# Delta rule scan: a chunk's steps in another order, and the four chains started 1 and 5 rounds apart

## The chip, the cores and the metric

The kernel runs on 1 core of one Trainium2 chip. The metric is the device time of one execution in microseconds (us), as the median of several executions.

## The reference, cut to what matters

The kernel computes a whole two-block model (Hyena, gated linear attention, gated delta rule, attention, MLP). The change touches only the gated delta rule of the first block, for 4 heads of width 96, over 1024 + 256 tokens, forward and backward:

```python
def step(s, xs):                                  # one chunk; here 10 chunks of 128 tokens, per direction
    gcum = jnp.cumsum(gc, axis=-1)
    diff = gcum[..., :, None] - gcum[..., None, :]
    kb = kc * bc[..., None]
    a = -jnp.einsum('bhid,bhjd->bhij', kb, kc) * jnp.exp(jnp.where(strict, diff, -jnp.inf))
    sol = lax.linalg.triangular_solve(eye - a, rhs, left_side=True, lower=True, unit_diagonal=True)
    w, u = sol[..., :dk], sol[..., dk:]
    v_new = u - w @ s                             # needs the state s of the chunk before
    attn = jnp.einsum('bhid,bhjd->bhij', qc, kc) * jnp.exp(jnp.where(incl, diff, -jnp.inf))
    o = (qc * jnp.exp(gcum)[..., None]) @ s + attn @ v_new
    s_new = jnp.exp(g_last)[..., None] * s + jnp.einsum('bhjd,bhje->bhde', kc * jnp.exp(g_last - gcum)[..., None], v_new)
```

Everything but `v_new`, `o` and `s_new` can be computed for a chunk before the state of the chunk before it is known. The two context chunks (256 tokens) come first and have no `o`.

## The kernel before, in words

The program is a list of stages; each engine gets its instructions of all stages in one fixed order, and waits on semaphores where it needs another engine's result. `GdnScan` is the stage of the delta rule. Before it comes `GdnProj`, behind it `GlaProj`, whose loads start in the scan's tail: SP loads four weight blocks after the last but one chunks, and POOL loads back `hT` in halves, the first halves after `X` of the last chunk of both directions (line 2205), the next after their last matmuls.

Inside the scan there are four chains, one for each direction `d` (0, 1) and parity `q` (0, 1) of the place of a chunk in its direction's order (`GDN_ORDER`, line 1216: context chunks at places 0 and 1, then eight chunks). A chain has its own tiles (`DT`, `LT`, `A`, `XF`, `qe`, `X`, `vn`, `C`, `XT`, `M1`) and two PSUM banks, 4d+2q and 4d+2q+1, used in turns; opening a bank waits until what last used it is free. Below, A is the chain (d 0, q 0), B (1, 0), C (0, 1) and D (1, 1).

`chains` (line 1616) gives the order of every engine but SP. It goes round by round: in a round it takes the next step of `rest` (5 gate projections and 8 transposes of q, in banks 6 and 7, which are D's too) and then the next step of A, B, C and D. A step is what stands between two `yield`s, and each engine's class (`GdnTensor`, `GdnScalar`, `GdnVector`, `GdnPool`) says what that engine does in it. `late(run, k)` holds a chain back by k rounds: A 0, B 5, C 10, D 15.

The steps of a chunk:
- `decay`: DVE adds and cuts the differences of the decays in `DT` (4 instructions, L1962), whose rows SP has loaded (`pairs` in `sync`, L1677 and L1678).
- `triangle`: PE computes `k k^T` (L1797, L1799), ACT takes the exponentials of `DT` (L1901, L1904), and DVE multiplies both into `LT` (L1970, L1972).
- `first`: DVE makes the first inverse of 2x2 blocks (L1979) and turns it into `X` (L1982), from `C`, which POOL has made of `LT` (`pairs_of_two`, L2062).
- `left` and `right`, n 1 to 6: the inverse is doubled in size six times. PE multiplies (L1815, L1831; for n 6 L1812, L1828), DVE masks or subtracts and turns (L1990, L2004, L2011); for n 6 ACT does it (L1912, L1926), and POOL makes `kd` in `X`'s place (L2081). In left 3 ACT takes the exponential of `qe`, in left 5 POOL multiplies q into it.
- `queries`: PE computes `k q^T` (L1840), DVE multiplies the decays into it (L2019, L2020). Only for the eight chunks behind the context.
- `old`: PE multiplies k and the state (L1851), DVE completes the right side (L2029).
- `new`: PE solves (L1864), ACT copies (L1933).
- `state`: PE computes the state's update (L1876) and the output (L1887, L1889); DVE updates the state (L2038, L2041) and adds the output (L2047), or ACT copies it (L1941).

A chunk takes 18 rounds (17 for a context chunk): first; left 1, right 1; left 2, right 2; queries; left 3 to right 6; triangle of the chain's next chunk; old; new; state. `decay` of the next chunk stands in the round of left 5; POOL's `pairs_of_two` of the next chunk in the round of old.

Of the kernel before, what the change touches and what calls it, by code (L numbers as in the profile page):

```python
# [1585 lines left out]
class GdnScan(Stage):  # L1586
# [29 lines left out]
    def chains(self, make, rest=()):  # L1616

        st, rest = [0, 0], iter(rest)

        def run(d, q):  # L1620
            s = make(d, q)
            s.decay(q)
            yield
            s.triangle(q)
            yield
            for place in range(q, 10, 2):
                more = place + 2 < 10
                s.first(place)
                yield
                for n in range(1, 7):  # L1630
                    s.left(place, n)
                    if n == 5 and more:
                        s.decay(place + 2)
                    yield
                    s.right(place, n)
                    yield
                    if n == 2 and GDN_ORDER[d][place] < 8:
                        s.queries(place)
                        yield
                if more:  # L1640
                    s.triangle(place + 2)
                yield
                while st[d] < place:
                    yield
                s.old(place)
                yield
                s.new(place)
                yield
                s.state(place)
                st[d] = place + 1  # L1650
                yield

        interleave([rest] + [late(run(d, q), 10 * q + 5 * d) for q in range(2) for d in range(2)])

    def rest(self, gate, normal):

# [82 lines left out]
class GdnSteps:  # L1739
# [17 lines left out]
        pass  # L1757

    def triangle(self, place):
        pass  # L1760

    def first(self, place):
# [130 lines left out]
class GdnScalar(GdnSteps):  # L1893
# [1 line left out]
        super().__init__(stage, e, d, q)  # L1895
        self.S = stage.sig("scalar")

    def triangle(self, place):
        e, S, d, c, DT = self.e, self.S, self.d, self.chunk(place), self.ch["DT"]
        e.wait_ge(*self.at(*self.key("DT", d, c)))  # L1900
        e.activation(DT[:, 0:256], DT[:, 0:256], ACT.Exp).then_inc(S.sem, S.up())  # L1901
        for h in range(4):
            x = DT[self.J, 256 + 64 * h:320 + 64 * h]
            e.activation(x, x, ACT.Exp, bias=self.m.ngc[self.J, c, 4 * d + h:4 * d + h + 1]).then_inc(  # L1904
                S.sem, S.up(self.key("decay", d, c)))
# [144 lines left out]
class GdnPool(GdnSteps):  # L2050
# [30 lines left out]
            e.tensor_tensor(h4(self.ch["X"], 96), h4(m.ktm[:, c, :], 96), bc(m.kdE[:, c, 4 * d:4 * d + 4], 96),  # L2081
                            ALU.mult).then_inc(G.sem, G.up(self.key("kd", d, c)))

    def old(self, place):
        if place + 2 < 10:
            self.pairs_of_two(place + 2)


class HeadOut(Stage):
# [3183 lines left out]
```

## Time and profile before

| | us |
|---|---|
| median of 3 runs (3770.93 to 3776.23) | 3774.03 |
| profiled execution, its own time | 3778.23 |
| its span on the core | 3776.4 |
| PE busy in the span | 3650.1 (97%) |
| DVE busy | 1730.8 (46%) |
| ACT busy | 955.7 (25%) |
| POOL busy | 608.9 (16%) |
| first instruction in the order of `chains` on PE to the last (274.24 to 563.10) | 288.9 |

The span is what the trace covers. PE is the matmul engine, DVE the vector engine, ACT the scalar engine, POOL GpSimd, SP the queue that issues most DMAs. The program writes an fp32 matmul once, the trace lists it twice, so that eight matmuls stand as x16. Matmuls overlap with the next: what a group costs PE is best read from its start to the start of the next group.

### The profile page before, as it was taken

To read this page: it belongs to the slowest core of one execution; us is meant where nothing else is said; L and a number is where in the kernel's file an instruction comes from. 1 tells how busy PE (TensorE), PEld (TensorE's weight loads), DVE (VectorE), ACT (ScalarE), POOL (GpSimd) and SP (SyncE) were. 2 spreads that over 40 slices of the span, in tenths; PEclk is the share of its full clock that TensorE was granted. 3 is DMA by queue.
4 is the path that set the end of the run, shared out by engine and by line. 5 is a ranking of instruction groups with operands and counts; after the bars stand their busy time and mean duration, and the time that the engine had idled before them with its cause. 6 is when DMAs were issued, how large, how long until landed. Compare 5 with 4: busy or idle time off the path is not lost.

```text
span 3776.4 us, 48772 instructions
## 1 busy us (share of the span) xinstructions
PE 3650.1 (97%) x19588; PEld 2297.1 (61%) x19588; DVE 1730.8 (46%) x3843; ACT 955.7 (25%) x1766; POOL 608.9 (16%) x550
## 2 busy tenths in 40 slices
PE   6999999989999999999999999999999999999998
PEld 3578875854485444444444578876664558876654
DVE  3877763364361333333334745522541374523531
ACT  5223323122000300000004413312551321312531
POOL 4001210140001322222213302211001101211001
PEclk8999989999999999999999999999999999999999
DMA  6301121272462111111111312310011402310021
GB/s 204 135 10 30 34 74 59 71 250 81 157 210 101 55 45 45 45 45 45 45 36 34 146 54 71 89 60 23 1 57 34 169 24 84 95 60 23 1 84 45
DMA packets 195726, 276.56 MB, mean 73 GB/s; under 512 B 27469, under 2 KB 133560, under 8 KB 194864
## 3 DMA queue, kind: packets, MB, share of 16 engines
q1 hardware_dynamic: 181856, 205.18, 17.3%
q0 software_dynamic: 13648, 68.26, 4.8%
q8 instruction: 158, 2.59, 0.3%
q14 instruction: 64, 0.52, 0.0%
HBM read 238.60 MB, written 34.81 MB: 72 GB/s over the span
## 4 chain that ended last, share of the span: by engine, by line
PE 87%; DVE 7%; issue 2%; ACT 2%; DMA 1%; POOL 0%; POOLq 0%; DVEq 0%; SPq 0%; ACTq 0%
PE ps L3296 18%; PE ps L3167 9%; PE ps L1038 9%; PE ps L4258 7%; PE ps L1060 6%; PE ps L4551 4%; PE ps L4728 3%; PE ps L2926 3%; PE ps L1125 2%; PE ps L4208 2%; PE ps L4785 2%; PE ps L4768 2%; PE ps L3364 1%; DVE big L1207 1%; PE ps L4243 1%
## 5 line engine op out<-in xcount | busy, mean ns | idle before, releaser
L3296 PE MATMUL ps<-big 128*128 128x512 f32 x1624 | 697.1, 592 | 0.0
L3296 PEld LDWEIGHTS ps<-big 128*128 128x128 f32 x1624 | 308.6, 190 | 388.4 <-issue 385.3
L1038 PE MATMUL ps<-big 128*128 128x512 f32 (+1 forms) x1056 | 403.5, 542 | 0.0
L3167 PE MATMUL ps<-big 128*128 128x512 f32 (+1 forms) x896 | 359.3, 562 | 3.0 <-DVE big L4915 2.0
L1038 PEld LDWEIGHTS ps<-big 128*128 128x128 f32 x1056 | 200.1, 191 | 197.1 <-issue 190.7
L3167 PEld LDWEIGHTS ps<-big 128*128 128x128 f32 x896 | 169.6, 190 | 187.7 <-issue 180.8
L3489 DVE SCALAR_TENSOR_TENSOR big<-ps,big 128x512 f32<-128x512 f32 x212 | 159.2, 751 | 242.7 <-PE ps L3296 208.7
L4258 PE MATMUL ps<-big 128*128 128x256 f32 x1152 | 252.6, 379 | 0.0
L4258 PEld LDWEIGHTS ps<-big 128*128 128x128 f32 x1152 | 217.2, 190 | 29.3 <-issue 0.7
L1060 PE MATMUL ps<-big 128*128 128x256 f32 (+1 forms) x1344 | 229.0, 332 | 0.0
L1060 PEld LDWEIGHTS ps<-big 128*128 128x128 f32 x1344 | 208.0, 191 | 22.2 <-ACT big L2340 2.5
L3188 DVE SCALAR_TENSOR_TENSOR big<-ps,big 128x512 f32<-128x512 f32 (+1 forms) x56 | 39.8, 713 | 311.8 <-PE ps L3167 294.6
L728 POOL TENSOR_TENSOR big<-big 128x512 f32<-128x512 f32 (+1 forms) x90 | 109.5, 1221 | 439.0 <-ACT big L718 437.0
L1207 DVE SCALAR_TENSOR_TENSOR big<-big 128x1024 f32<-128x1024 f32 x130 | 168.8, 1298 | 4.6
L718 ACT ACTIVATE big<-big 128x512 f32<-128x512 f32 (+1 forms) x120 | 68.6, 595 | 391.9 <-DVE big L3188 310.3
L4551 PE MATMUL ps<-big 128*128 128x512 f32 (+1 forms) x416 | 158.5, 543 | 1.9 <-DVE big L4442 1.9
L4879 DVE CUSTOM_DVE_ANT_0 big<-ps,big 128x512 f32<-128x512 f32 (+2 forms) x144 | 96.0, 704 | 133.9 <-PE ps L4756 129.3
L4728 PE MATMUL ps<-big 128*128 128x256 f32 x576 | 132.5, 383 | 0.0
L1125 PE MATMUL ps<-big 128*128 128x512 f32 (+1 forms) x320 | 126.7, 552 | 3.0 <-ACT big L1185 2.0
L3479 DVE TENSOR_TENSOR big<-big,ps 128x512 f32<-128x512 f32 x45 | 30.8, 684 | 213.6 <-PE ps L3296 213.6
L4551 PEld LDWEIGHTS ps<-big 128*128 128x128 f32 x416 | 78.9, 190 | 80.8 <-issue 76.1
L4728 PEld LDWEIGHTS ps<-big 128*128 128x128 f32 x576 | 106.5, 190 | 27.0 <-DVE big L4883 9.7
(506 smaller groups left out, 5309.5 us busy)
## 6 DMA issues: line engine op xcount, KB each, us to landing
big<-in_w_mlp SPq DMA_DIRECT2D x32, 1024.0 KB, 5.2
big<-in_w_in SPq DMA_DIRECT2D x29, 1024.0 KB, 5.4
big<-in_w_mod SPq DMA_DIRECT2D x24, 1024.0 KB, 7.9
big<-in_w_ada SPq DMA_DIRECT2D x24, 1024.0 KB, 7.0
big<-us_scratch SPq DMA_DIRECT2D x72, 256.0 KB, 4.5
hs_scratch<-big POOLq DMA_DIRECT2D x3, 5120.0 KB, 17.9
big<-c_dft SPq DMA_DIRECT2D x12, 1024.0 KB, 5.5
xs_scratch<-big POOLq DMA_DIRECT2D x16, 640.0 KB, 3.4
```

The source lines that it names most:

```text
L728: e.tensor_tensor(self.acc[i], self.acc[i], self.sq[q % len(self.sq)][:, 0:n], ALU.add).then_inc(G.sem, G.up(("added", self.tag, q), ("sum ...
L1038: t = e.matmul(b[:, 0:n], wv[:, k, 128 * m:128 * m + 128], K.hT[:, k, t0:t0 + n], start=(k == 0), stop=(k == 7))
L1060: t = e.matmul(b[:, 0:nn], K.hT[:, k, 128 * i:128 * i + 128], wv[:, k, 0:nn], start=(k == 0), stop=(k == 7))
L1125: t = e.matmul(b[:, 0:n], wv[:, k, 128 * m:128 * m + 128], K.hT[:, k, t0:t0 + n], start=(k == 0), stop=(k == 7))
L1207: e.scalar_tensor_tensor(dlat, zlat[:, :, tap:tap + c.seg], c.wcol(m, tap), dlat, ALU.mult, ALU.add).then_inc(V.sem, V.up((self.tag, c.wha ...
L2926: x = e.matmul(b[:, 0:ncol], v[:, t, 128 * k:128 * k + 128], src[:, 4 * half + t, :], start=(t == 0), stop=(t == 3))
L3167: t = e.matmul(b[:, 0:n], wv[:, k, c:c + 128], cat[:, k, t0:t0 + n], start=(k == 0), stop=(k == 7))
L3296: t = e.matmul(z, w[:, k, c], y, start=(first and k == 0), stop=(k == nk - 1), skip_group_check=not first)
L3489: e.scalar_tensor_tensor(x, self.bank(u)[:, :], self.gcol[:, c:c + 1], x, ALU.mult, ALU.add).then_inc(V.sem, V.up(*keys))
L4258: x = e.matmul(b[:, 256 * q:256 * q + 256], m.hT[:, k, 128 * t:128 * t + 128], wv[:, k, :], start=(k == 0), stop=(k == 7))
L4551: t = e.matmul(b[:, 0:n], wv[:, k, c:c + 128], K.hT[:, k, t0:t0 + n], start=(k == 0), stop=(k == 7))
L4728: t = e.matmul(b[:, 0:256], wv[:, k, 128 * (j % 2):128 * (j % 2) + 128], K.hT[:, k, 256 * p:256 * p + 256], start=(k == 0), stop=(k == 7))
```

## The change

It reorders the steps of a chunk and changes how far apart the chains start; no instruction is added or left out. `queries` goes into the round of `first`; `decay` of the next chunk into the round of `old`, and ACT's exponentials of it (which stood under `triangle`) with it; `triangle` of the next chunk into the round of `new`, ahead of it; POOL's `pairs_of_two` into the round of `state`. A chunk then takes 16 rounds. B starts 1 round behind A, C 5, D 6.

```diff
             for place in range(q, 10, 2):
                 more = place + 2 < 10
                 s.first(place)
+                if GDN_ORDER[d][place] < 8:
+                    s.queries(place)
                 yield
                 for n in range(1, 7):
                     s.left(place, n)
-                    if n == 5 and more:
-                        s.decay(place + 2)
                     yield
                     s.right(place, n)
                     yield
-                    if n == 2 and GDN_ORDER[d][place] < 8:
-                        s.queries(place)
-                        yield
+                while st[d] < place:
+                    yield
+                if more:
+                    s.decay(place + 2)
+                s.old(place)
+                yield
                 if more:
                     s.triangle(place + 2)
-                yield
-                while st[d] < place:
-                    yield
-                s.old(place)
-                yield
                 s.new(place)
                 yield
                 s.state(place)
                 st[d] = place + 1
+                if more:
+                    s.pairs(place + 2)
                 yield

-        interleave([rest] + [late(run(d, q), 10 * q + 5 * d) for q in range(2) for d in range(2)])
+        interleave([rest] + [late(run(d, q), 5 * q + d) for q in range(2) for d in range(2)])
...
 class GdnScalar(GdnSteps):
-    def triangle(self, place):
+    def decay(self, place):
         e, S, d, c, DT = self.e, self.S, self.d, self.chunk(place), self.ch["DT"]
         e.wait_ge(*self.at(*self.key("DT", d, c)))
...
 class GdnPool(GdnSteps):
-    def old(self, place):
-        if place + 2 < 10:
-            self.pairs_of_two(place + 2)
+    def pairs(self, place):
+        self.pairs_of_two(place)
```

## Rows read from the trace of the kernel before

**Rows 1.** The page, its second part: busy tenths and granted clock in 40 slices.

```profile
PE   6999999989999999999999999999999999999998
...
PEclk8999989999999999999999999999999999999999
```

**Rows 2.** Stretches: length, PE, PEld, DVE, ACT, POOL busy (x instructions), clock, DMA share, GB/s.

```profile
274.24:300.00 25.76, 24.39 (x388) 21.86 (x388) 12.34 (x38) 8.65 (x24) 1.44 (x2) 1.00 0.14 33
300.00:318.80 18.80, 16.20 (x384) 14.74 (x383) 17.44 (x56) 9.41 (x30) 3.83 (x5) 0.99 0.14 34
318.80:335.00 16.20, 16.20 (x255) 15.16 (x255) 10.30 (x32) 1.33 (x4) 1.55 (x2) 0.59 0.03 7
335.00:367.80 32.80, 28.23 (x661) 25.84 (x661) 27.94 (x87) 11.04 (x31) 6.25 (x7) 1.00 0.12 31
367.80:420.85 53.05, 49.22 (x1121) 45.18 (x1121) 41.75 (x129) 17.90 (x48) 11.12 (x12) 1.00 0.13 33
...
540.30:563.10 22.80, 18.77 (x242) 16.68 (x241) 6.92 (x20) 4.15 (x10) 1.56 (x2) 0.58 0.69 221
sum 288.86, PE 264.50 PEld 241.48 DVE 208.87 ACT 87.67 POOL 50.55; mean PE 29.39 PEld 26.83 DVE 23.21 ACT 9.74 POOL 5.62
```

**Rows 3.** Waits of PE's weight loads, 367 to 527 us: total, times, longest.

```profile
PEld ps L1815 <- DVE big L1982: 10.4, 12, 1.3
```

**Rows 4.** Timeline, 419 to 433 us: start, us, engine, line, operation, tiles [idle before].

```profile
419.57 0.45 DVE L1982 STREAM_TRANSPOSE big<-big 128x256 f32<-128x256 f32 x1
...
420.17 0.68 PE L1815 MATMUL ps<-big 64*64 64x64 f32 x16 [1.20 <-DVE big L1982]
...
420.78 0.92 PE L1876 MATMUL ps<-big 128*96 128x96 f32 x8
...
421.63 0.39 PE L1887 MATMUL ps<-big 128*64 128x96 f32 x4
...
423.11 0.50 PE L1812 MATMUL ps<-big 64*64 64x64 f32 x5
...
427.25 0.69 PE L1797 MATMUL ps<-big 96*64 96x64 f32 x16
...
428.33 1.59 PE L1831 MATMUL ps<-big 64*64 64x32 f32 x48
...
429.85 0.88 PE L1851 MATMUL ps<-big 96*64 96x96 f32 x16
...
430.66 0.68 PE L1815 MATMUL ps<-big 64*64 64x64 f32 x16
...
431.27 1.16 PE L1840 MATMUL ps<-big 96*128 96x128 f32 x8
...
432.36 0.68 PE L1815 MATMUL ps<-big 64*64 64x64 f32 x16
```

**Rows 5.** Groups of DVE's instructions by line, 285 to 565 us.

```profile
L1990 DVE TENSOR_TENSOR big<-ps,big 128x256 f32<-128x256 f32 x99 | 39.5, 414 | 6.5 <-PE ps L1815 5.5
L2011 DVE STREAM_TRANSPOSE big<-big 128x256 f32<-128x256 f32 x80 | 35.6, 445 | 2.7
L2004 DVE TENSOR_TENSOR big<-big,ps 128x128 f32<-128x128 f32 x100 | 27.0, 270 | 10.6 <-PE ps L1831 9.7
```

**Rows 6.** Head: last gate projection (PE), the row load behind it (SP), landing of L1678.

```profile
283.47 2.05 PE L1562 MATMUL ps<-big 128*128 128x128 f32 x16
...
285.55 1.23 SPq L1677 DMA_DIRECT2D big<-us_scratch  x2
...
DMA to landing us min/median/max: 2.7/2.9/3.9
```

**Rows 7.** Tail: first weight block (SP), first halves of `hT` (POOL); KB and us to landing.

```profile
540.46 0.40 SPq L190 DMA_DIRECT2D big<-in_p_gla_a  x1
...
556.85 1.56 POOL L2205 DMA_DIRECT2D big<-hs_scratch  x2 [17.34 <-ACT big L1926]
...
big<-in_p_gla_k SPq DMA_DIRECT2D x1, 1024.0 KB, 6.5
...
big<-in_w_in SPq DMA_DIRECT2D x1, 1024.0 KB, 11.8
```

More of the change, by code:

```diff
@@ L1759, in triangle @@
     def triangle(self, place):
+        pass
+    def pairs(self, place):
         pass
@@ L2082, in right, with pairs @@
                             ALU.mult).then_inc(G.sem, G.up(self.key("kd", d, c)))
-    def old(self, place):
-        if place + 2 < 10:
-            self.pairs_of_two(place + 2)
+    def pairs(self, place):
+        self.pairs_of_two(place)
 class HeadOut(Stage):
```

## Prediction, made before the changed kernel was run

> **What bounds the kernel now.** First the page: PE is busy in 9 tenths of nearly every slice and its clock is granted in full but for a tenth here and there [rows 1]. So a gain must come out of PE's idle time or out of time at half clock, in the stretch that the change touches. That stretch I cut by the view of windows [rows 2]: from 274.24 to 563.10 us the scan takes 288.9 us. The reader should compare length and PE busy of each stretch: 25.76-24.39 = 1.4 us idle, 18.80-16.20 = 2.6, none, 32.80-28.23 = 4.6, in the tail 22.80-18.77 = 4.0; the sum row has 288.86-264.50 = 24.4 in all, so 24.4-12.6 = 11.8 us lie in 367.8 to 540.3.
>
> A full period (18 rounds, 4 chunks, 367.8 to 420.85) takes 53.05 us: PE busy 49.2, DVE 41.75 (79%). That is a PE-bound loop with a hole of 3.8 us. The waits name the hole: in 367 to 527 us the weight loads of L1815 wait for DVE's L1982 12 times, 10.4 us of the 11 us or so idle there [rows 3]. This is left 1 of a chunk, waiting for the first X. The timeline shows one [rows 4]: L1982 starts at 419.57 and takes 0.45, and left 1 stands at 420.17 behind 1.20 us of nothing. Why: state of the same chain is only three other chains' steps ahead, DVE must still update the state and then do first, and PE has no step of this chain in the round of first.
>
> Half clock: at 318.8 to 335 the mean is 0.59 and in the tail 0.58 [rows 2], so PE is at 1.2 instead of 2.4 GHz for most of both. At full clock a period runs 1121 listed matmuls in 49.2 us, 43.9 ns each. By that the 255 of 318.8 to 335 are worth 11.2 us (5.0 lost), the 242 of the tail 10.6 (22.80-10.6 = 12.2 lost, clock and idling together). Floor of the scan: 264.5 - 5.0 - (18.8-10.6) = 251.3 us; above it lie 37.6: head and first cycle to 367.8 13.6 (8.6 idle + 5.0 clock), middle 11.8, tail 12.2.
>
> **The change, part by part.** Rounds: before, a chain needs 2 + 17 + 4x18 = 91 and the last starts 15 late: 106. After: 2 + 5x16 = 82, and 6: 88. That is no 17% of time, since PE's work stays; what counts is how rounds are filled.
>
> *Prices of steps*, from start to start on PE [rows 4]: left or right 0.61 alone (430.66 to 431.27), but three in a row 428.33 to 429.85, 0.51 each, mean taken 0.54; old 0.81 (429.85), new the same by its equal shape; queries 1.09; triangle 1.08; update of the state 0.85, output 1.48; left 6 and right 6 about 0.4, half a step's matmuls. Sum of a chunk: 5.4+0.8+0.81+0.81+1.09+1.08+0.85+1.48 = 12.3, four make 49.3, which agrees with the 49.2 of the window. DVE: left 0.41, right 0.27+0.45 = 0.72 [rows 5]; 41.75/4 = 10.4 a chunk in all, of which 10 steps take 5x0.41+5x0.70 = 5.6; the other 4.9 are decay and old about 1.0 each, triangle 0.8, first 0.8, queries and state about 1.2 each (by shape, from the same kinds of instruction, with overlap).
>
> *Queries beside first.* PE now has 1.09 us of this chain's own work between state and left 1, where it waited 10.4/12 = 0.87 on average, 1.2 at most. On DVE first stands ahead of the queries' products, so X is not delayed. The holes go, except where DVE is late: I take 0 to 0.3 each. If the cover fails, the 0.87 stay.
>
> *Triangle in the round of new.* PE does 1.08 us of k k^T before it needs DVE's old, so new's wait is covered better than before. What is queued behind DVE's decay: old's products (1.0 later), and behind ACT's exponentials (5 instructions) another chain's right 6 copy, which is needed two rounds later. SP's row load is issued after the products of the queries, now 13 rounds ahead of decay: its 2.9 us [rows 6] are hidden. POOL makes C in the round of state, behind at most one product with qe; state's 2.3 us on PE cover it. The load of qe is issued after state and used in left 3: six rounds instead of seven, hidden.
>
> *Offsets.* With A at round r, B is r-1, C r-5, D r-6. Adding the prices round by round, PE needs 2.2 us in a round of four plain steps, and up to 5.3 where a state and a triangle with new meet; DVE 2.1 to 4.4. Most rounds have PE above DVE; the exceptions are the two behind the first of C and D (DVE 3.4 against PE 2.7) and at old of C and of B (3.0 against 2.3). DVE falls about 1 us behind and PE waits for it in the plain rounds. I take 1.3 us idle a period, between 0.3 (no wait) and 3.8 (the old hole comes back elsewhere). The stretch of 367.8 to 540.3 is 3.25 periods: 11.8 falls to 4.2, **-7.6** (ends: -10.8 and 0).
>
> *Tail.* Before, D runs alone at the end and C and D for five rounds ahead of that. After, the last state of B is five rounds before the end, and C and D have left: right 5, four n-6 steps, two old, two new, two outputs: 0.54+1.6+1.62+1.62+2.96 = 8.3 us at full clock. The two chains can't fill the rounds, so I expect half clock again: 15 us, 7 lost. 12.2 falls to 7, **-5** (ends: -9.5, with full clock and D's path alone; 0 if idling grows to what is there now). A rule of the Trainium skill, "Trainium Kernel Development and Optimization", section Key Constraints, says that DMAs from SP, ACT and POOL share the same 16 engines. The trace agrees: the DMA share in the tail is 0.69 at 221 GB/s, with both sources at work [rows 2, 7]. This matters for the third rival.
>
> *Head.* B now starts at once. But C's rows are loaded only after the last gate projection. In before that started at 283.47, took 2.05, SP issued at 285.55 and the third load lands 1.3+2.9 us later [rows 6]. C's decay used to come six rounds later; now it is in the next round, and DVE waits in order for about 2 us, with A's and B's steps behind it; then D's rows. Worse, D shares banks 6 and 7 with the transposes of `rest`. Before, D began in round 15, after the 13 rounds of `rest`; now its triangle (round 7) takes bank 6, and the next transpose waits until DVE has made D's LT: decay, five exponentials, products, 3.5 to 4 us during which PE is held, with A, B and C behind it. Idle in the head: 4.0 now (to 318.8), about 5.5 after; the 4.6 idle of 335 to 367.8 (holes of the same kind) fall to 2. Half clock stays at 5.0. 13.6 becomes 12.5, **-1** (ends: -7, no hole and no half clock; +7, a second half-clock stretch as long as the one seen and 2 us more idle).
>
> On the clock: it fell at 318.8 although PE was busy in 86% of the 18.8 us before. "TensorE: Matmul & The Clock Gate", Part 1 of the Trainium skill, says that half rate is the default and activity lifts it. By that rule the hole of D would bring the fall about 20 us earlier and cost what it costs now, 5.0; without the rule the head would be 5 better. No other term hangs on it.
>
> *Sum:* -7.6 -5 -1 = -13.6 us. The profiled execution took 3778.2 (span 3776.4 and 1.8 around it) and would take 3764.6. It stands 4.2 above the median of the runs, so against that: 3774.0 - 13.6 = 3760.4. Outside the scan nothing changes but the moment it begins.
>
> **Rivals.** Within 0.2% (7.5 us) of 3774.0 I call it the same, about what a measurement of this kernel can tell from none.
>
> 1. *DVE takes the hole over.* At 79% busy and in fixed order, DVE lags behind each pile of first, queries and old, and PE waits as much as now. For: DVE above PE in five rounds of sixteen. Against: the sum over a period is 41.75 against 49.2. Then the middle gives 0 to 3, the tail 5, the head 0: -6.5, 3767.5.
>
> 2. *Slower: both directions do their heavy steps in neighbouring rounds.* The place is the rounds from old to queries of A with B and of C with D. If DVE is empty while PE runs a state (2.3 us) and PE empty while DVE works off what follows, each of the two piles in a period costs about 4 us instead of the 1.9 of today: 8 a period for 3.8, +4.2x3.25 = +13.7 in the middle, +3 in the first cycle, tail -5, head -1: about +11, 3785. It decides from 3.8 + 6/3.25 = 5.6 us idle a period. For: offset 1 puts them next to each other, where 5 kept them apart. Against: while A is in state, C and D have plain steps.
>
> 3. *The tail waits for DMA.* Four weight blocks, the larger ones of 1 MB, start after the last but one chunks, from 540.46 on, 22.6 us before the end; now it is some 15. The last of them took 11.8 to land, k's 6.5, and the first halves of hT, which GlaProj needs first, are issued at 556.85, 6.3 before the end [rows 7]. The two met no more in before; now they do, some 5 MB in the 15 us, where 221 GB/s move 3.3 MB. With the share at 0.69 there is room for half of the rest, and some 3 us of the tail's 5 are lost: 3763.4. It is inside my range.
>
> 4. *The clock stays up.* Denser rounds in head or tail, no half clock in one of them: 5 to 10 more: 3752.
>
> That the order isn't what it says can be excluded: it is a fixed list.
>
> **How the numbers follow.** Main case with the third 0.52, its own range 3753 to 3767; first rival 0.21; second 0.10; fourth 0.17. Faster by over 0.2% (below 3766.5): 0.50 of the main case, 0.17 of the fourth, 0.03 of the first: 0.70; same (the rest of the first, 0.01 to 0.02 of the others) 0.19; slower (above 3781.6) 0.11. The range that leaves out two in ten: 3748 to 3773; the slow case lies outside, with the extreme of the fourth.
>
> **What would show it.** Right: the waits of L1815 for L1982 nearly gone in the middle; S updates (L1876) of one chain about 50.5 us apart instead of 53.1; the scan about 275 us long; C, D ending one round apart. In the head a wait of 3 to 4 us on PE before a transpose (L1576), ended by DVE L1970 or L1972. Wrong: PE's waits move to DVE L2011, L1990 or L2029 with 3 us or more a period (first rival), or over 5.6 (second); a wait for hs_scratch or weights at the start of GlaProj above the 0.8 of today (third); a clock below 1.00 in the middle would overturn the sum.

## The result, and the profile after

The changed kernel takes 3745.65 us (median of 4, 3741.8 to 3748.65), the kernel before 3775.13 beside it: ratio 0.9923, 95% interval 0.9910 to 0.9936, that is 24 to 34 us less, 29.5 by the medians. Forecast were 13.6 less, with 3748 as the low end.

The page of the changed kernel, its span, PE busy and granted clock in 40 slices:

```profile
span 3746.8 us, 48772 instructions
...
PE   6999999999999999999999999999999999999998
...
PEclk8999999999999999999999999999999999999999
```

The span fell from 3776.4 to 3746.8. By the page alone nothing else shows: as in [rows 1] PE is busy nearly everywhere. The scan has to be cut again, by the same marks as [rows 2] (length; PE, PEld, DVE, ACT, POOL busy; clock; DMA share; GB/s):

```profile
275.01:300.00 24.99, 21.55 (x336) 19.63 (x336) 13.78 (x45) 8.61 (x28) 2.90 (x4) 0.99 0.18 41
300.00:308.00 8.00, 8.00 (x186) 7.26 (x184) 5.61 (x16) 1.78 (x3) 0.00 (x0) 0.83 0.13 29
...
340.00:369.10 29.10, 25.84 (x642) 24.60 (x638) 25.59 (x72) 7.99 (x21) 7.66 (x8) 0.94 0.11 30
369.10:416.20 47.10, 46.65 (x1124) 44.20 (x1120) 43.62 (x129) 18.05 (x48) 11.22 (x13) 1.00 0.14 37
...
463.30:510.25 46.95, 46.06 (x1100) 43.54 (x1096) 43.50 (x130) 14.79 (x39) 11.20 (x12) 1.00 0.07 20
...
516.66:530.40 13.74, 11.76 (x178) 10.89 (x176) 4.61 (x14) 4.15 (x10) 1.56 (x2) 0.75 0.94 306
sum 255.39, PE 244.41 PEld 229.55 DVE 213.09 ACT 88.18 POOL 51.90; mean PE 27.16 PEld 25.51 DVE 23.68 ACT 9.80 POOL 5.77
```

The reader should compare with [rows 2]:
- The whole: 255.4 us for 288.9, so 33.5 less. PE busy is 244.4 for 264.5 (20.1 less), idle 11.0 for 24.4 (13.4 less).
- A full period, 369.10 to 416.20: 47.10 us for 53.05. Idle 0.45 for 3.8, and PE busy 46.65 for 49.22 with the same matmuls. DVE now is busy 43.6 of 47.1 (93%).
- The clock is 1.00 in the periods. The stretch from 300 holds some 3 us at half, and that from 340 (0.94) another 3.5, at 357 to 361, where before 16.2 us ran at 0.59.
- The tail from B's last output is 13.7 us for 22.8, at a clock of 0.75 for 0.58.

An estimate from these columns (one minus the clock, times PE busy, stretch by stretch) puts the time lost to half clock at 14.7 us before and 6.1 now. So the 33.5 are 13.4 of idle time, some 9 of half clock, and some 11 by which PE is busy for less time at full clock with the same work.

By position: from A's state update at place 2 to the one at place 8 (three periods) 141.2 us for 158.5, 17.3 less; from there to the end 20.1 for 36.9, 16.7 less; up to there 94.1 for 93.6. The head is no shorter, but C and D are further on when it ends: 1896 listed matmuls have run in it for 1681 before. The 215 more are worth 9.4 us at the 43.9 ns of the prediction, and by that estimate the head gave some 9 us and the tail some 7, though by position all of it shows in the tail.

The waits of PE's weight loads, first in the head (275 to 367), then over two periods (369 to 463):

```profile
PEld ps L1576 <- DVE big L1975: 3.1, 1, 3.1
```

```profile
PEld ps L1834 <- DVE big L1993: 1.1, 2, 0.5
```

The first is the hole behind D's triangle: a transpose of q waits 3.1 us for bank 6, until DVE has made D's LT. In the second 1.1 us in 94 is all that PE waits for: two right steps, for what DVE makes of the left product. The hole of [rows 3] is gone; left 1 no longer waits for the first X.

The timeline of PE in the middle (start, us, engine, line, tiles):

```profile
430.89 0.69 PE L1800 MATMUL ps<-big 96*64 96x64 f32 x16
...
431.87 0.83 PE L1867 MATMUL ps<-big 128*64 128x96 f32 x15
...
432.47 0.89 PE L1854 MATMUL ps<-big 96*64 96x96 f32 x16
...
433.29 0.65 PE L1834 MATMUL ps<-big 64*64 64x32 f32 x16
...
433.78 0.66 PE L1818 MATMUL ps<-big 64*64 64x64 f32 x16
...
434.37 0.92 PE L1879 MATMUL ps<-big 128*96 128x96 f32 x8
```

Triangle, new and old stand in a row here. New (L1867) starts at 431.87 and B's old (L1854) at 432.47: 0.60 us between them, part of new having run beside the end of the triangle. The plain steps behind go 433.29, 433.78, 434.37: 0.49 and 0.59. In [rows 4] the same triangle takes 1.08, an old 0.81 (0.82 here), a plain step 0.61. Triangle and new together take 1.58 here (430.89 to 432.47), where their prices in the prediction add up to 1.89.

The end of the scan: POOL's first halves of hT, the start of GlaProj, the last weight block's landing:

```profile
522.12 1.56 POOL L2207 DMA_DIRECT2D big<-hs_scratch  x2 [14.08 <-ACT big L1929]
...
531.59 1.94 PE L2261 MATMUL ps<-big 128*64 128x512 f32 x8 [1.19 <-DMA big<-hs_scratch]
...
big<-in_w_in SPq DMA_DIRECT2D x1, 1024.0 KB, 21.0
```

GlaProj waits 1.19 us for hT, and the fourth weight block takes 21.0 us to land for the 11.8 of [rows 7]. With the scan starting 0.8 later and this wait, 31.7 of the 33.5 us are left at GlaProj's first matmul (531.59 for 563.25), and 29.6 in the span.

### The profile page after: what moved, and what is told of

Read it like the earlier page. It is cut to its first block, busy times and chain, and to the rows that moved or that the text cites. A ratio compares the mean times of both kernels' runs of the same rounds, so it can differ in the third digit from the quotient of the medians.

```text
span 3746.8 us, 48772 instructions
## 1 busy us (share of the span) xinstructions
PE 3635.7 (97%) x19588; PEld 2287.4 (61%) x19588; DVE 1734.3 (46%) x3843; ACT 956.4 (26%) x1766; POOL 610.2 (16%) x550
## 4 chain that ended last, share of the span: by engine, by line
PE 88%; DVE 6%; issue 2%; ACT 2%; DMA 1%; POOL 0%; POOLq 0%; DVEq 0%; SPq 0%; ACTq 0%
PE ps L3298 19%; PE ps L3169 9%; PE ps L1038 9%; PE ps L4260 7%; PE ps L1060 6%; PE ps L4553 4%; PE ps L4730 3%; PE ps L2928 3%; PE ps L1125 2%; PE ps L4210 2%; PE ps L4787 2%; PE ps L4770 2%; PE ps L3366 1%; PE ps L1818 1%; DVE big L1207 1%
```

## The experiments

Two readings turn up in nearly all of them: the length of a full period (4 chunks, from A's state update to its next) with its PE busy, and the clock in it. Times are medians beside the kernel before on the same chip; "us less" is the ratio of the runs times 3775. A trace is one execution of several, and half clock differs between executions of one kernel: the kernel before ran 3769.7 to 3782.0 us at mean clocks of 0.992 to 0.987 over the span, e13's 3759.8 to 3783.0 at 0.990 to 0.983.

**e1, only the offsets.**

```diff
(kernel before)
-        interleave([rest] + [late(run(d, q), 10 * q + 5 * d) for q in range(2) for d in range(2)])
+        interleave([rest] + [late(run(d, q), 5 * q + d) for q in range(2) for d in range(2)])
```

> The list of 18 rounds of the kernel before, with the chains started 0, 1, 5 and 6 rounds late. In the changed kernel a period of 4 chunks takes 47.1 us, of which PE is busy 46.6; before it took 53.05 and 49.2. So PE's work itself got cheaper by 2.6 us, which the prediction had held fixed. Theory S (shapes): a step on taller tiles (96 or 128 rows: triangle, old, new, state, queries) costs some 0.1 us at each side where it meets a step on 64x64 tiles, and the change lets such steps stand side by side. In a period there are 20 such blocks before, 10 after; here 14. S expects PE busy about 47.9 a period, idle about 2 (the wait of left 1 is covered for A and C by the next chain's state, not for B and D), and with the short head and tail about 3753 us. Theory W (waits): PE's steps are shorter only because their waits are over when they are reached, and it is the list that does that: PE busy about 49, the hole of left 1 stays at 3 to 3.5 a period, 3764 us from head and tail alone.

3770.8, ratio 0.9985 (0.9975 to 0.9996): 6 us less, by the medians 4. Two periods:

```profile
373.16:425.62 52.46, 49.53 (x1123) 46.41 (x1121) 43.76 (x129) 18.25 (x48) 11.23 (x12) 0.97 0.13 34
425.62:481.30 55.68, 53.18 (x1123) 49.59 (x1120) 43.41 (x129) 18.25 (x48) 11.21 (x12) 0.91 0.12 31
```

The period hardly shrinks (52.5, then 55.7), and the clock is down to 0.97 and 0.91. Both theories missed: the hole of left 1 nearly went (its wait for L1982 is 0.6 us), but 2.9 and 2.5 us of idle time a period stayed for 3.8, and the clock took its share. (Its order has 13 blocks of tall steps, and the kernel before 17, not the 14 and 20 of the expectation.)

**e2, only the list.** The changed kernel with the old offsets.

```diff
-        interleave([rest] + [late(run(d, q), 5 * q + d) for q in range(2) for d in range(2)])
+        interleave([rest] + [late(run(d, q), 10 * q + 5 * d) for q in range(2) for d in range(2)])
```

> The changed list of 16 rounds, with the chains started 0, 5, 10 and 15 rounds late as before. Then D stands one step ahead of A, and directly before it in PE's order. Blocks of tall tiles in a period: 12. Theory S expects PE busy about 47.4 a period and idle about 1, so a period of 48.4, but the long tail of the kernel before (12 us over its work) and its late start of D: about 3755 us. If the offsets did all of it (PE's work and the tail), the period would stay above 52 and the time at 3770.

3774.3, ratio 1.0000 (0.9990 to 1.0009): nothing. Two periods:

```profile
376.27:426.71 50.44, 47.44 (x1124) 44.17 (x1120) 42.17 (x129) 17.67 (x48) 11.27 (x12) 1.00 0.14 35
426.71:482.13 55.42, 51.51 (x1124) 48.01 (x1121) 43.98 (x130) 18.08 (x49) 11.08 (x12) 0.91 0.12 31
```

The first, at full clock, is 50.4 us, with PE busy 47.4 as expected but 3.0 idle; the second, with the clock at 0.91, is 55.4. So neither half of the change brings what both bring together, and between these two periods, one at full clock and one at 0.91, lie 5.0 us.

**e3, another order in the round.** The changed kernel, its chains in the order A, C, B, D:

```diff
-        interleave([rest] + [late(run(d, q), 5 * q + d) for q in range(2) for d in range(2)])
+        interleave([rest] + [late(run(d, q), 5 * q + d) for d in range(2) for q in range(2)])
```

> The changed kernel, but inside a round the chains come in the order A, C, B, D: the same steps in the same rounds with the same lateness, only that a step of C, which is on 64x64 tiles when A and B are in their heavy steps, stands between A and B. Blocks of tall tiles in a period: 16 instead of 10. Theory S expects PE busy 47.8 to 48.2 a period instead of 46.6, and 3751 to 3753 us. Theory W (early waits) expects 46.6 and 3746, since no wait comes closer.

3753.7, ratio 0.9941 (0.9926 to 0.9956), 22 us less: 8 of the 29.5 are gone. The period:

```profile
366.65:415.95 49.30, 48.77 (x1125) 45.04 (x1121) 42.97 (x129) 18.13 (x48) 11.24 (x13) 1.00 0.13 35
...
381.67 0.69 PE L1800 MATMUL ps<-big 96*64 96x64 f32 x16
...
382.72 0.88 PE L1867 MATMUL ps<-big 128*64 128x96 f32 x16
...
383.53 0.66 PE L1834 MATMUL ps<-big 64*64 64x32 f32 x16
```

PE busy 48.8 for 46.65, idle 0.5 as in the changed kernel, clock full. The same steps are in the same rounds; only their neighbours differ. What PE is busy with thus costs 2.1 us more a period when the tall steps of A and B don't touch. The last three lines show it on two steps in which nothing waits: from the triangle's start to that of the right behind new it is 1.86 us; in the changed kernel, to that of the old behind new, 1.58. This part of the theory held, a little above its range. About 5 of the 8 us are in the scan; hT is waited for 2.3 us behind it, and GlaProj's first matmuls then run at half clock.

**e4, queries in a round of their own again.** The changed kernel with

```diff
                 s.first(place)
-                if GDN_ORDER[d][place] < 8:
-                    s.queries(place)
                 yield
...
                     yield
+                    if n == 2 and GDN_ORDER[d][place] < 8:
+                        s.queries(place)
+                        yield
```

> The changed kernel with queries in a round of their own behind right 2 again, 17 rounds a chunk behind the context. The prediction's step says that queries beside first fill the hole before left 1: here it should come back for the chains whose left 1 has only plain steps ahead (B and D), about 1 us each, 2 to 3 us idle a period more, and 0.4 us of PE work more by S: about 3756 us. Rival: the other direction's state covers the hole with offset 1 already, and the time stays at 3746 to 3748.

3756.6, ratio 0.9951 (0.9936 to 0.9965), 18 us less than before and 11 more than the changed kernel. A period, and the wait that came back:

```profile
367.98:416.99 49.01, 47.83 (x1124) 44.70 (x1120) 43.66 (x129) 18.13 (x48) 11.18 (x13) 1.00 0.13 36
...
PEld ps L1819 <- DVE big L1986: 1.6, 4, 0.5
```

The wait of left 1 (L1819 here) for the first X (L1986) is back, four times in two periods, but with 1.6 us in all, 0.8 a period. The rest of the 1.9 us by which a period is longer is mostly PE busy, 47.8 for 46.65. Not all of the 11 us are in the scan, which is only 2.5 longer: at GlaProj's start PE waits 4.8 us for hT instead of 1.2, and the first eight listed matmuls take 3.6 us instead of 1.9.

**e5, both directions in the same round.**

```diff
-        interleave([rest] + [late(run(d, q), 5 * q + d) for q in range(2) for d in range(2)])
+        interleave([rest] + [late(run(d, q), 5 * q + 0 * d) for q in range(2) for d in range(2)])
```

> The changed kernel with B in the same round as A and D in that of C (chains 0, 0, 5 and 5 rounds late), so that both directions do each step one right behind the other. Blocks of steps on tall tiles in a period of 4 chunks, counted from the order: 17 before, 10 in the changed kernel, 8 here (16 in order A C B D, 12 with the list only). PE busy was 49.2, 46.65, 48.7 and 47.4 us: a straight line of 0.36 us a block. Theory S (shapes) expects 45.9 a period here and, with DVE at 43.6 us of work, idle of 0.5 to 2: 3740 to 3746 us. If the line is an accident and each pair's hand-over matters instead, PE busy stays at 46.6 and waits for DVE rise, since the same chain order leaves one step less between state and left 1: 3748 to 3752.

3780.6, ratio 1.0014 (1.0005 to 1.0023): 5 us slower than before. Two periods:

```profile
379.84:430.97 51.13, 46.81 (x1125) 43.85 (x1121) 42.42 (x128) 18.24 (x48) 11.25 (x13) 1.00 0.13 34
430.97:484.16 53.19, 49.51 (x1125) 46.85 (x1121) 43.07 (x129) 18.24 (x48) 11.50 (x13) 0.94 0.12 33
```

The straight line of 0.36 us a block is refuted: 8 blocks, and PE busy 46.8, not 45.9. Idle is 4.3 a period, and the clock falls. Counted from the order, a left stands right behind another chain's left 12 times in a period, and a right behind a right 12 times; in the changed kernel 3 and 3, in the kernel before 9 and 9 (left 6 and right 6 left out). That is where the theory of e12 came from.

**e6, no transpose in the round behind D's triangle.** The changed kernel, with

```diff
         for t in range(8):
+            if t == 3:
+                yield
+                yield
             normal("q", t)
             yield
```

> The changed kernel, but the list of the gate projections and transposes of q rests for two rounds behind its third transpose, so that no transpose asks for bank 6 in the round behind D's triangle. In the changed kernel PE stands still for 3.0 us there and the clock falls to half for about 3 us behind it. Theory B (banks): the hole goes, PE waits later at most 1 us for what DVE has in front, the clock stays up: 2 to 4 us less, 3742 to 3744. Rival: DVE's wait for D's decay rows and exponentials holds A, B and C anyway, the hole only moves: 3745 to 3746.

3747.5, ratio 0.9924 (0.9908 to 0.9941): as the changed kernel. The 3.1 us wait of the transpose is gone, but shorter holes, 1.9 us in all, stand just ahead at 292 to 297, and the clock falls all the same, for longer at that place (from 296.6 to 303.4, for 299.3 to 302.7). By the marks used above the scan is 253.6 us for 255.4 (the 252.2 that e10 builds on starts 1.4 us too late). That is no gain of the edit: e9's trace, with the transposes untouched, has 254.0, e10's, with the edit, 255.7. The start of GlaProj:

```profile
528.33 3.35 PE L2264 MATMUL ps<-big 128*64 128x512 f32 x8 [2.84 <-DMA big<-hs_scratch]
```

2.84 us of waiting for hT instead of 1.19, and eight listed matmuls in 3.3 us, at half clock, for 1.94. Theory B is right about the one long wait and wrong about the clock; its rival, that the hole only moves, fits better.

**e7, the triangle one round earlier.** The changed kernel with

```diff
                 if more:
                     s.decay(place + 2)
+                yield
+                if more:
+                    s.triangle(place + 2)
                 s.old(place)
                 yield
-                if more:
-                    s.triangle(place + 2)
                 s.new(place)
```

> The changed kernel with decay in a round of its own ahead of old and triangle in the round of old instead of new: 17 rounds a chunk, PE's order otherwise nearly kept, 10 blocks of tall steps as in the changed kernel. Theory S expects PE busy 46.6 to 46.9 a period and the time up by 0 to 4 us: 3746 to 3750. If it is the number of rounds that counts (the list of 16 for 18), a seventeenth round costs a sixteenth of what the change brought in the middle at least, some 2.9 us a period: about 3757.

3767.5, ratio 0.9975 (0.9966 to 0.9985), 9 us less than before, 20 more than the changed kernel: far outside both. Two periods and the wait:

```profile
368.87:419.65 50.78, 47.18 (x1124) 44.49 (x1120) 43.76 (x130) 18.06 (x48) 11.20 (x13) 1.00 0.14 35
419.65:473.86 54.21, 50.10 (x1124) 47.14 (x1121) 45.19 (x134) 18.12 (x48) 11.27 (x13) 0.94 0.12 32
...
PEld ps L1868 <- DVE big L2033: 2.8, 2, 1.4
```

PE busy is 47.2, a little above what was expected of the blocks. But new (L1868) waits for old's right side (DVE L2033) 1.4 us each for two chains in a period, idle is 3.6, and in the second period the clock is down at 0.94, 3.4 us more. In the changed kernel, where the triangle stands between old and new, that wait is not there. But e7 also adds a round, as e4 does, and what that alone costs here was not run.

**e8, C and D 8 and 9 rounds late.**

```diff
-        interleave([rest] + [late(run(d, q), 5 * q + d) for q in range(2) for d in range(2)])
+        interleave([rest] + [late(run(d, q), 8 * q + 1 * d) for q in range(2) for d in range(2)])
```

> The changed kernel with C and D 8 and 9 rounds late instead of 5 and 6: 10 blocks in a period as in the changed kernel, the heavy steps of the two pairs half a period apart, head and tail three rounds longer. S expects PE busy 46.6 a period and idle below 1. If a short head and tail are worth what the prediction gave the tail (5 us for the rounds saved), the time rises by 4 to 7: 3750 to 3753. If the tail counts little beside PE's work, 3746 to 3748.

3754.4, ratio 0.9940 (0.9923 to 0.9957), 6 to 9 us more than the changed kernel. A period:

```profile
418.31:466.22 47.91, 46.93 (x1124) 44.34 (x1120) 42.60 (x129) 18.45 (x49) 11.52 (x12) 1.00 0.15 36
```

47.9 us with PE busy 46.9, idle 1.0: 0.8 worse a period. By position the scan is 7.0 us longer: 2.2 in the head, where the clock is at half at 355 to 370, 2.5 over the three periods, 2.3 behind them. What a short tail is worth by itself this does not show.

**e9, q's and v's weight blocks wait for hT's first half.**

```diff
         self.cm_sync(e, K.A["p_gla_k"], 0, 2)
+        e.wait_ge(*self.at("hT half in", "gla", 0))
         self.cm_sync(e, K.A["p_gla_q"], 0, 2)
```

> The changed kernel, but SP holds the third and fourth weight block of GlaProj (q's and v's, 1 MB each) until the first half of hT's first block has landed. In the changed kernel PE waits 1.19 us for hT at GlaProj's start, the fourth block takes 21.0 us to land instead of 11.8, and the first halves of hT are issued at 522.1 among them. Theory D (the third rival of the prediction: loads compete at the end of the scan): the wait goes, 1 to 2 us less, 3744. Rival: q's and v's blocks come too late then and PE waits for weights later in GlaProj: 3746 to 3750.

3744.9, ratio 0.9918 (0.9903 to 0.9933). The start of GlaProj, with its first and second halves:

```profile
525.18 1.89 PE L2262 MATMUL ps<-big 128*64 128x512 f32 x8
...
535.47 1.94 PE L2262 MATMUL ps<-big 128*64 128x512 f32 x8 [1.33 <-DMA big<-hs_scratch]
```

The first wait is gone, and the second halves are waited for 1.33 us instead. The third rival of the prediction describes something real, 1.2 us in the changed kernel, and holding back two loads moves it more than it removes it. The interval holds the changed kernel's 0.9923, so that no gain is shown.

**e10, both diffs of e6 and e9 together.**

> Both edits together: the transposes of q rest two rounds, and q's and v's blocks are held back. With the rest alone the scan got 3.2 us shorter (252.2 for 255.4 us), but PE waited 2.84 us for hT at its end instead of 1.19, and ran the first matmuls of GlaProj at half clock; the time did not fall. Theory D expects the wait gone and the 3.2 us to show: 3741 to 3743. If the loads aren't what takes them back, 3745 to 3748.

3743.4, ratio 0.9912 (0.9896 to 0.9929). It is the fastest of all by its median, 2 us ahead of the changed kernel, but its interval holds the changed kernel's 0.9923, so that it is not shown to beat it. Its trace is of its slowest execution (3749.6): 255.7 us of scan, the clock at half from 300 to 308, and no wait ahead of GlaProj's first matmul.

**e11, only the queries in the round of first.** The kernel before with

```diff
                 s.first(place)
+                if GDN_ORDER[d][place] < 8:
+                    s.queries(place)
                 yield
...
-                    if n == 2 and GDN_ORDER[d][place] < 8:
-                        s.queries(place)
-                        yield
```

> The kernel before with nothing changed but the queries in the round of first: 17 rounds, chains 0, 5, 10 and 15 rounds late, decay and triangle where they were. The prediction's largest term is this move: the waits of left 1 for the first X (10.4 us in 367 to 527, 3.5 a period) should go. By the prediction alone: 10 to 12 us less, 3764. By what e2 showed (all of the list, old offsets: the waits for L1985 nearly gone, but those for DVE's right steps up, and the clock falling in the middle) it gives 0 to 4 us: 3771 to 3775. Blocks of tall steps: 16 to 17 a period as before, so PE busy should stay at about 49.

3752.3, ratio 0.9940 (0.9925 to 0.9955): 23 us less (24.5 by the medians). This one edit gives about four fifths of the whole. The stretch that ran at half clock before, and a period:

```profile
318.80:335.00 16.20, 15.68 (x398) 14.58 (x393) 15.54 (x49) 4.64 (x14) 2.40 (x4) 1.00 0.12 32
404.51:452.36 47.85, 47.57 (x1123) 44.41 (x1121) 41.12 (x129) 18.02 (x48) 11.15 (x12) 1.00 0.13 36
```

A period is 47.85 us with the old offsets and 17 rounds, idle 0.3. From 318.8 to 335 the clock is full, and 398 listed matmuls run where [rows 2] has 255. A's state update of place 2 comes at 356.65 for 367.8: 11 us of the gain are ahead of it, much of that the half clock that did not come. PE busy is 47.6 a period with 16 blocks of tall steps, where 49 were expected and e3, also with 16, has 48.8; so the blocks alone don't set it. Both expectations of mine missed, the prediction's by half.

**e12, e11 with offsets that break the turns.**

```diff
-        interleave([rest] + [late(run(d, q), 10 * q + 5 * d) for q in range(2) for d in range(2)])
+        interleave([rest] + [late(run(d, q), 10 * q + 4 * d) for q in range(2) for d in range(2)])
```

> As e11 (queries in the round of first, nothing else), but the chains start 0, 4, 10 and 14 rounds late. With 0, 5, 10, 15 no left stands right behind another chain's left and no right behind a right in a period; with 0, 4, 10, 14 twelve pairs of each do (kernel before: nine and nine; changed kernel: three and three). Blocks of tall steps 15 (e11: 16). A right takes DVE 0.72 us and a left 0.41, PE 0.5 each, so three rights in a row are 2.2 us of DVE against 1.5 of PE. Theory T (turns of left and right): idle of 2 to 4 us a period comes back, the clock falls in the middle, 3762 to 3772. Theory Q (the queries beside first fill the hole, whatever the order): 3751 to 3755 like e11.

3768.1, ratio 0.9973 (0.9964 to 0.9982), 10 us less: 12 of e11's 23 are gone. A period:

```profile
389.76:439.96 50.20, 48.69 (x1123) 44.98 (x1120) 42.45 (x129) 18.19 (x49) 11.15 (x12) 1.00 0.15 34
```

50.2 us for 47.85: 1.2 of it idle (1.5 for 0.3), 1.1 in PE busy, at full clock, with the queries beside first as in e11 and one block of tall steps less. The waits of PE are for DVE's left products (L1989, 1.5 us). So moving two chains by one round, which breaks the turns of left and right (12 pairs of each for none), takes away about half of what the move of the queries gave. The clock did not fall in the middle, against what I expected.

**e13, e11 with offsets 5 and 1.**

```diff
-        interleave([rest] + [late(run(d, q), 10 * q + 5 * d) for q in range(2) for d in range(2)])
+        interleave([rest] + [late(run(d, q), 5 * q + 1 * d) for q in range(2) for d in range(2)])
```

> e11 with the chains 0, 1, 5 and 6 rounds late: 11 blocks of tall steps, three pairs of lefts and of rights, short tail. It differs from the changed kernel only in decay and triangle (before in left 5 and in a round of their own) and 17 rounds. If the blocks set PE's work, PE busy is 47.0 a period and the time 3746 to 3750. If the triangle in the round of new is needed with these offsets (e7, with it in the round of old, came to 3767), 3755 or more.

3777.0, ratio 0.9989 (0.9973 to 1.0004): no gain shown. Two periods:

```profile
382.93:441.43 58.50, 56.45 (x1122) 53.30 (x1120) 44.52 (x128) 18.17 (x48) 11.26 (x12) 0.82 0.12 30
441.43:493.18 51.75, 48.76 (x1122) 45.85 (x1120) 43.36 (x126) 18.17 (x48) 11.27 (x12) 0.98 0.12 33
```

It differs from the changed kernel in decay and triangle only (with ACT's and POOL's share of them), and so has 17 rounds for 16. 51.75 us a period at nearly full clock and 58.5 at 0.82, for 47.1. With the offsets 5 and 1 the gain of the queries is lost without the new places of decay and triangle; which of the two, or the seventeenth round, does it was not run apart.

**e14, e11 with offsets 8 and 1.**

```diff
-        interleave([rest] + [late(run(d, q), 10 * q + 5 * d) for q in range(2) for d in range(2)])
+        interleave([rest] + [late(run(d, q), 8 * q + 1 * d) for q in range(2) for d in range(2)])
```

> e11 with the chains 0, 1, 8 and 9 rounds late: no pair of lefts or rights and 12 blocks instead of 16. By both theories together the best middle of this list: PE busy 46.5 to 47.0 and idle under 0.7 a period, tail as in e8: 3744 to 3750. Theory Q alone: about 3750 by the shorter tail.

3820.9, ratio 1.0112 (1.0094 to 1.0130): 42 us slower than before, where I expected the best middle. A period and its waits:

```profile
355.78:420.33 64.55, 59.01 (x1060) 55.66 (x1056) 43.98 (x130) 17.32 (x46) 11.19 (x12) 0.74 0.10 27
...
PEld ps L1814 <- DVE big L2010: 3.6, 3, 1.5
PEld ps L1811 <- DVE big L2010: 2.4, 2, 1.2
```

5.5 us idle, in two places, and the clock falls behind each of them, twice in every period (368 to 385 and 402 to 418): 0.74 on average. 12 blocks and no pair of lefts or rights did not help. Counting neighbours is no substitute for following what DVE has in hand when a left 6 or left comes.

**e15, the changed kernel with offsets 4 and 1.**

```diff
-        interleave([rest] + [late(run(d, q), 5 * q + d) for q in range(2) for d in range(2)])
+        interleave([rest] + [late(run(d, q), 4 * q + d) for q in range(2) for d in range(2)])
```

> The changed kernel with C and D 4 and 5 rounds late instead of 5 and 6: 9 blocks, two pairs of lefts and of rights, and the state of A only two rounds ahead of C's old. By blocks and turns 46.3 to 46.6 PE busy a period and 3742 to 3746. If the state comes too close, waits of old or new for DVE's state update appear: 3750 or more.

3760.3, ratio 0.9958 (0.9943 to 0.9972), 13 to 15 us more than the changed kernel. A period and a wait:

```profile
374.50:423.28 48.78, 46.90 (x1124) 44.07 (x1120) 43.95 (x129) 18.30 (x48) 11.33 (x12) 1.00 0.14 36
...
PEld ps L1867 <- DVE big L2032: 1.1, 2, 0.8
```

PE busy 46.9, idle 1.9: for 1.1 of it new (L1867) waits for old's right side (L2032), so it came too close, though to old and not to the state update.

## Why the prediction was right or wrong

**What bounds the kernel.** Right: a PE-bound loop with a hole before left 1 and 12 us to get in the tail. The hole was rightly named and the edit that fills it rightly found: with it alone the waits for the first X go (e11).

**Queries beside first: right in mechanism, too small in size.** I put the whole middle at -7.6, its best end at -10.8, by holding PE busy fixed at 49.2 a period and taking only idle time away. Measured: 5.95 a period for the changed kernel, -17.3 over three periods, more than the end of my range. e11 alone has 5.2 a period. State updates were to come 50.5 us apart and come 47.1 apart; the scan was to be about 275 us and is 255. The failed step is the "Floor of the scan", 251.3 us: it holds PE's work at 49.2 us a period whatever stands beside what, and so puts a change of it at nothing. The changed kernel's PE is busy 244.4 us in all, some 238 without its own half clock, and 46.65 a period. In the three periods idle time fell by 9.3 us, where the forecast of 1.3 a period has some 7; the other 7.9 are PE busy. A step's price from start to start [rows 4] holds what its neighbours do to it. e3 shows one part: the same rounds, other neighbours, 2.1 us of PE busy a period. e12 shows another: 1.1 us of PE busy and 1.2 idle when left and right no longer take turns. A wait shorter than the 0.1 to 0.2 by which matmuls overlap hides in PE busy; that this is what e12's 1.1 is made of was only argued.

**Idle in the middle.** I took 1.3 a period (0.3 to 3.8); it is 0.45. That PE would wait for DVE in plain rounds was right in kind: the 1.1 us left in two periods wait for DVE's left product.

**Triangle in the round of new.** I called its gain a better cover and gave it no price. With the new offsets it counts for much: with the triangle elsewhere the kernel shows no gain (e13, 3777.0) or 9 us (e7, 3767.5), and e7's trace has a wait of 2.8 us a period ahead of new that the changed kernel lacks. Both runs also have a seventeenth round, so the triangle's share of the 20 to 25 us was not shown apart; in e4 such a round, with the queries in it, costs 11. With the old offsets e11 does without the triangle there, and with it (e2) the whole gain of e11 is gone.

**The offsets.** I took them for head and tail. Alone they give 4 to 6 us (e1); 8 and 1, 5 and 0, 4 and 1 are all worse than 5 and 1, by 6 to 35 us, each with more waiting in the middle (e8's share of it is 2.5 of some 7).

**Tail.** -5 forecast, as 12.2 over its work falling to 7. The tail from B's last output is 13.7 us for the 15 I gave it, that is 5.4 over the 8.3 of work: -6.8. Right, somewhat too small, clock and all: it still falls to half there (0.75).

**Head.** The hole behind D's triangle came as described, 3.1 us for 3.5 to 4, ended by DVE L1975, which is the L1972 named. The clock fell behind it, 20 us earlier than before, as forecast; but it came back within about 3 us, not 16. It fell once more, at 357, for some 3.5 us, behind ten us with 3.2 idle; the prediction had no second fall in its main case. "TensorE: Matmul & The Clock Gate", Part 1 of the Trainium skill, has half rate as the default that activity lifts. The trace agrees with the direction: the fall at 299 stands behind 3.1 us in which PE did nothing, the rise at 303 behind work without a gap (2.00 us busy of 2.00). How long the clock stays down is not settled by it: 3 us here, 13.5 before, both with PE busy throughout. And the head did not keep the 5.0 us of half clock: by the clock column it lost some 3, for 6.8 before by the same estimate. -1 was forecast for head and first cycle; by the count of matmuls it gave some 9, which by position shows up in the tail. Removing the one long wait won nothing that can be told from the spread (e6, e10).

**The clock in the middle.** The prediction said that a clock below 1.00 there would overturn the sum. It is 1.00 in the changed kernel, but in e1, e2, e5, e7, e13 and e14 it falls to 1.2 GHz in the middle, in periods with 2.0 to 5.5 us idle, and such a period is 2 to 7 us longer than its neighbour at full or nearly full clock. e12 (1.5 idle), e15 (1.9), e8 (1.0) kept the full clock in the periods shown. So removing a hole can be worth more than its length. But idle time a period does not tell which kernel falls: e2's first period with 3.0, e7's with 3.6, e5's with 4.3 and the kernel before with 3.8 in four short pieces kept 1.00. What decides is open.

**Rivals.** The first (DVE takes the hole over) is what e2 does (3.9 us in two periods for DVE's L2014) and in part e5, not the changed kernel. The second, slower by neighbouring heavy steps, had its sign wrong: neighbouring heavy steps save PE time (e3); but a slower kernel lies one offset away (e5). The third was real and small in the changed kernel, 1.2 us; in e3, e4 and e6 the same wait is 2.3 to 4.8. The fourth was the nearest in time, 3752, and still short: there was less half clock, some 9 us of it by the estimate above, but also PE's work, which it left alone.

**The sum.** -7.6 -5 -1 against, by position, -17.3 in three periods and -16.7 behind them, +0.5 ahead, 33.5 in all, of which 4 are lost outside the scan: 0.8 by its later start, 1 at GlaProj's start, 2 behind. In the prediction's own terms the three periods were to give some 7 and gave 17.3, head and tail 6 and gave 16, the head by work it did earlier. "TensorEngine Tiling (Array Packing)" of the Trainium skill, under Key Properties, says that changing the tiling mode drains TensorE. e3 agrees in direction: with the tall steps apart the shape changes more often, and PE is busy 2.1 us more a period; no run here shows a drain by itself.

What is not settled: how much of the 2.6 us of PE busy a period comes from tall steps side by side, how much from turns and hidden waits; the two counts (17, 10 blocks; 18, 6 pairs) rank e3 (16 blocks, 6 pairs), e2 and e12 and fail on e5 and e14. Whether the triangle, decay or the number of rounds makes the difference in e7 and e13 was not run.

## What to carry to other kernels

Don't treat an engine's busy time as fixed when only the order changes: a step's start-to-start price depends on the step behind it (e3), and short waits may hide in it. In a loop of interleaved chains fill the round in which a chain gives the bounding engine nothing, and check for each pair of steps what stands between producer and consumer, since a step one round earlier costs 20 of the 29 us (e7). Gains of such edits don't add up, and one experiment alone misleads: to the kernel before, the queries alone give 23 us (e11), with the new offsets 4 and not clear of none (e13), with the new list nothing (e2), with both 29. Holes can cost more than their length where the clock falls behind them (e14).

## What the runs showed of the hardware that was not expected

- The granted clock of TensorE fell to 1.2 GHz in the middle of loops in which PE was idle 2.0 to 5.5 us in 52 to 65 (e1, e2, e5, e7, e13, e14), and stayed at 2.4 GHz, in the periods shown, where the idle was 0.3 to 1.9 (e11, e3, e8, e12, e15); but other periods with 3.0 to 4.3 idle (before, e2, e5, e7) kept it too. In the middle of e14 it fell twice a period, each time behind waits of up to 1.5 us.
- The same matmuls in the same rounds kept PE busy 46.65 or 48.8 us, by their order alone (e3); triangle and new, 40 listed matmuls on 96x64 and 128x64 tiles, took 1.58 us from their start to that of a step on 96x64 tiles, and 1.86 to that of one on 64x64 tiles (e3).
- With 3.25 MB of weights issued 5 us ahead of hT's halves, for 16 before, their last block landed after 21.0 us instead of 11.8; held back (e9), it lands after 13.0, and hT's second halves are late instead of the first.
